# Prefix sums of squares taken from token rows, and the second query tile ahead of the prefix

## The edit

The whole prefix is fetched once more as seven tiles of 128 tokens with tokens on partitions. ScalarE squares each tile with a running sum, which gives one sum per partition; it takes Ln and Exp of the 128x7 sums. VectorE multiplies the identity with them to seven diagonals, TensorE multiplies ones with the diagonals, which puts each token's factor on every partition, and VectorE copies the results to `rstd`. The own piece keeps its old way. The squares and sums of the two prefix pieces in the old layout are gone. The second query tile is loaded and multiplied ahead of the prefix, with five filler products around it where nine were; the third and the fourth are multiplied inside `x0`, and the row tiles are loaded ahead of the third one's weights.

```diff
@@ -205,8 +205,13 @@
 
         o_kT = top[0]
         kT = take("kT", [P, PT, HEADS * DK], F32)
-        sq = [at("sq0", [P, KT, HALF], F32, o_own), at("sq1", [P, KT, HALF], F32, o_kT), at("sq2", [P, KT, HALF], F32, o_own)]
-        assert KT * HALF * 4 <= KT * 4 * OWN * 4
+        sq = at("sq", [P, KT, OWN], F32, o_own)
+        norm_rows = (at("nrows0", [P, 4, D], F32, o_own), at("nrows1", [P, 3, D], F32, o_kT))
+        assert 4 * 4096 <= KT * 4 * OWN * 4 - 4 * OWN
+        row_sum, row_norm = tiny[:, 0, 0:PT], tiny[:, 1, 0:PT]
+
+        def norm_row(tt):
+            return norm_rows[0][:, tt, :] if tt < 4 else norm_rows[1][:, tt - 4, :]
         lev = [at(f"lev{n}", [P, HEADS * OWN + HEADS * B8 * 12], F32, o_kT + 5440 * n) for n in range(2)]
         att = at("att", [P, HEADS, CHUNK], F32, o_kT + 5440 * 2)
         attq = at("attq", [P, HEADS, QUAD], F32, o_kT + 5440 * 2 + 2048)
@@ -270,6 +275,7 @@
         dec = take("dec", [P, TOK], F32)
         xraw = [at("xraw0", [P, KT, OWN], F32, o_lru + 28672), at("xraw1", [P, KT, HALF], F32, o_lru),
                 at("xraw2", [P, KT, HALF], F32, o_lru + 14336)]
+        diag = at("diag", [P, PT, P], F32, o_lru)
         lraw = at("lraw", [P, 8, KT, P], F32, o_lru)
         assert 8 * 4096 <= top[0] - o_lru and 28672 + 4352 <= top[0] - o_lru
 
@@ -299,7 +305,7 @@
         s = {n: sem(n) for n in (
 
             "vec_in", "const_in", "mask_in", "aw_in", "wa2_in", "eps_ok", "tiny_ok", "dvec_ok", "aw_hi", "aw_lo",
-            "xg_ok", "xn_ok", "x_hi", "x_lo", "sq_own", "sq_act", "ssq_ok", "tree", "ms_done", "rms_ok", "rstd_ok",
+            "xg_ok", "xn_ok", "x_hi", "x_lo", "sq_own", "sq_act", "ssq_ok", "tree", "ms_done", "rms_ok", "rstd_ok", "diag_ok",
             "alo_done", "alo_f_ok", "alo_hi", "alo_lo",
 
             "hi_ok", "lo_ok", "job_done", "q_ok", "z_tanh", "silu_ok", "gate_ok",
@@ -407,16 +413,20 @@
             load(0)
             sp.dma_start(araw[:, :, :], t["w_low_rank"]).then_inc(s["aw_in"], 16)
             load(1)
+            load(2)
             for j in (1, 2):
                 for part in range(4):
                     load_x(j, part)
-            load(2)
-            load(3)
             load(4)
-            sp.dma_start(wa2_raw[:, :], t["w_a2"]).then_inc(s["wa2_in"], 16)
-            load_gates(0)
             for dst, name in ((ident[:, :], "ident"), (starts[:, :], "starts")):
                 sp.dma_start(dst, t[name]).then_inc(s["const_in"], 16)
+            sp.wait_ge(s["ssq_ok"], 1)
+            for tt in range(PT):
+                sp.wait_ge(s["x_hi"], x_split(1 + tt // 4, 2 * (tt % 4) + 1))
+                sp.dma_start(norm_row(tt), t["x_rows"][tt]).then_inc(s_x[1 + tt], 16)
+            sp.dma_start(wa2_raw[:, :], t["w_a2"]).then_inc(s["wa2_in"], 16)
+            load(3)
+            load_gates(0)
             for m in range(5, N_V):
                 load(m)
                 if LOADS[m][0] == "z" and LOADS[m][1] != "g" and int(LOADS[m][1]) > 1:
@@ -611,12 +621,15 @@
                                         start=(k == 0 and r == 0), stop=(k == KT - 1 and r == 1))
                 return ins
 
-            def square_sums(j):
-                pe.wait_ge(s["ssq_ok"], j + 1)
-                if j > 0:
-                    pe.wait_ge(s["rms_ok"], j)
-                dst = ps[:, 7, 0:PIECE[j].stop - PIECE[j].start]
-                pe.matmul(dst, ones[:, :], rstd[:, PIECE[j]], start=True, stop=True).then_inc(s["ms_done"], 1)
+            def square_sums():
+                pe.wait_ge(s["ssq_ok"], 1)
+                pe.matmul(ps[:, 7, 0:OWN], ones[:, :], rstd[:, PRE:TOK], start=True, stop=True).then_inc(s["ms_done"], 1)
+
+            def spread_norms():
+                pe.wait_ge(s["diag_ok"], 1)
+                pe.wait_ge(s["k_free"], 2)
+                pe.matmul(ps[:, 7, :], ones[:, :], diag[:, 0:4, :].rearrange("p a n -> p (a n)"), start=True, stop=True)
+                pe.matmul(ps[:, A + 2, 0:3 * P], ones[:, :], diag[:, 4:7, :].rearrange("p a n -> p (a n)"), start=True, stop=True).then_inc(s["ms_done"], 1)
 
 
             pe.wait_ge(s["eps_ok"], 1)
@@ -625,10 +638,13 @@
                 pe.matmul(ps[:, 5, 0:P], ones[:, :], ones[:, :], start=True, stop=True)
             pe.wait_ge(s["xg_ok"], 1)
             q_tile(0)
-            square_sums(0)
+            square_sums()
             pe.wait_ge(s["aw_lo"], 1)
             low_rank(0)
-            for i in range(9):
+            for i in range(3):
+                pe.matmul(ps[:, A + 2, 0:P], ones[:, :], ones[:, :], start=True, stop=True)
+            q_tile(1)
+            for i in range(2):
                 pe.matmul(ps[:, A + 2, 0:P], ones[:, :], ones[:, :], start=True, stop=True)
             pe.wait_ge(s["lo_ok"], 1)
             for j in (1, 2):
@@ -638,11 +654,7 @@
                         lr.then_inc(s["alo_done"], 1)
                     k0 = third("K0", j - 1, j, [k])
             k0.then_inc(s["k0_thirds"], 1)
-            q_tile(1)
             third("K0", 2).then_inc(s["job_done"], 1)
-            square_sums(1)
-            q_tile(2)
-            square_sums(2)
 
             for h in range(HEADS):
                 i0, i1 = 2 * h, 2 * h + 1
@@ -665,9 +677,12 @@
                     pe.wait_ge(s["lo_ok"], 2)
                     pe.wait_ge(s["k_free"], 1)
                     third("x0", 0)
-                    pe.wait_ge(s["rms_ok"], 3)
+                    third("x0", 1, ks=range(2))
+                    spread_norms()
+                    third("x0", 1, ks=range(2, KT))
+                    q_tile(2)
+                    pe.wait_ge(s["rstd_ok"], 1)
                     q_tile(3)
-                    third("x0", 1)
                     pe.wait_ge(s["alo_lo"], 1)
                     pe.wait_ge(s["aw_lo"], 2)
                     decay_logits(0)
@@ -918,25 +933,16 @@
                     act.wait_ge(s["job_done"], job(SPLITS[n - HL]) + 1)
                 act.activation(whi[:, n % HL], tile_at(m), ACT.Copy).then_inc(s["hi_ok"], 1)
 
-            def log_rms(j):
-                act.wait_ge(s["ms_done"], j + 1)
-                dst = rstd[:, PIECE[j]]
-                act.activation(dst, ps[:, 7, 0:dst.shape[1]], ACT.Ln, scale=1.0 / D, bias=eps[:, :]).then_inc(s["rms_ok"], 1)
-
-            def square(j, half):
-                tiles = slice(4 * half, 4 * half + 4)
-                act.wait_ge(x_landed(j, 4 * half), 16)
-                act.wait_ge(x_landed(j, 4 * half + 2), 16)
-                if j == 2:
-                    act.wait_ge(s["ssq_ok"], 1)
-                act.activation(sq[j][:, tiles, :], xraw[j][:, tiles, :], ACT.Square).then_inc(s["sq_act"], 1)
+            def square_row(tt):
+                act.wait_ge(s_x[1 + tt], 32)
+                act.activation(norm_row(tt), norm_row(tt), ACT.Square, accum_out=row_sum[:, tt:tt + 1]).then_inc(s["sq_act"], 1)
 
             act.wait_ge(s["vec_in"], 16)
             act.activation(tiny[:, 0, :], vec[:, :, R_LAM], ACT.Abs).then_inc(s["tiny_ok"], 1)
             act.wait_ge(s["tiny_ok"], 1)
             act.activation(tiny[:, 0, :], tiny[:, 0, :], ACT.Exp, scale=-1.0).then_inc(s["tiny_ok"], 1)
             act.wait_ge(s_x[0], 16)
-            act.activation(sq[0][:, :, 0:OWN], xraw[0][:, :, :], ACT.Square).then_inc(s["sq_own"], 1)
+            act.activation(sq[:, :, :], xraw[0][:, :, :], ACT.Square).then_inc(s["sq_own"], 1)
             act.wait_ge(s["xg_ok"], 1)
             act.activation(piece_of(0, 0), xg[:, :, :], ACT.Copy).then_inc(s["x_hi"], 1)
             act.wait_ge(s["aw_in"], 16)
@@ -944,21 +950,21 @@
             weight_hi("K0")
             x_hi(1, 0)
             x_hi(1, 1)
-            square(1, 0)
             x_hi(2, 0)
             x_hi(2, 1)
-            square(1, 1)
-            square(2, 0)
-            square(2, 1)
             weight_hi("x0")
+            act.wait_ge(s["eps_ok"], 1)
+            act.wait_ge(s["ms_done"], 1)
+            act.activation(rstd[:, PRE:TOK], ps[:, 7, 0:OWN], ACT.Ln, scale=1.0 / D, bias=eps[:, :]).then_inc(s["rms_ok"], 1)
+            for tt in range(PT):
+                square_row(tt)
+            act.wait_ge(s["sq_act"], PT)
+            act.activation(row_norm, row_sum, ACT.Ln, scale=1.0 / D, bias=eps[:, :]).then_inc(s["rms_ok"], 1)
+            act.wait_ge(s["rms_ok"], 2)
+            act.activation(row_norm, row_norm, ACT.Exp, scale=-0.5).then_inc(s["rms_ok"], 1)
+            act.activation(rstd[:, PRE:TOK], rstd[:, PRE:TOK], ACT.Exp, scale=-0.5).then_inc(s["rms_ok"], 1)
             act.wait_ge(s["wa2_in"], 16)
             act.activation(wa2[:, :], wa2_raw[:, :], ACT.Copy).then_inc(s["aw_hi"], 1)
-            act.wait_ge(s["eps_ok"], 1)
-            log_rms(0)
-            log_rms(1)
-            log_rms(2)
-            act.wait_ge(s["rms_ok"], 3)
-            act.activation(rstd[:, :], rstd[:, :], ACT.Exp, scale=-0.5).then_inc(s["rstd_ok"], 1)
 
             act.wait_ge(s["alo_f_ok"], 1)
```

(46 more changed lines are left out.)

## The program it belongs to

```python
def rms_norm(x, g):
    y = x * lax.rsqrt(jnp.mean(x * x, axis=-1, keepdims=True) + EPS)
    return y * g

xn = rms_norm(x, norm_g)                      # tokens x 1024
proj = jnp.einsum('btd,dn->btn', xn, w_in)    # x_lru, z, q, k, v, z_gla, a_lo, gates
# a_lo -> forget gates; x_lru -> convolution, gates, recurrence; q, k, v -> chunked attention
```

## The kernel as it stood

| what | value |
|---|---|
| time, median of 3 | 399.81 us |
| profiled execution: its time, span of the slowest core | 400.23 us, 398.5 us |
| spans of the 8 cores | 392.3 to 398.5 us |
| granted TensorE clock, cores 0, 1, 4, 5 | 0.964 to 0.966 |
| granted TensorE clock, cores 2, 3, 6, 7 | 0.941 to 0.943 |
| TensorE busy | 387.5 us (97%) |
| VectorE, ScalarE, GpSimd busy | 263.0, 205.0, 80.3 us |
| DMA | 54.50 MB, mean 137 GB/s |

### Its profile

How to read it: one execution, slowest core, us unless ns; L and a number is a source line. 1 busy time by engine, 2 the same in 40 slices (tenths; PEclk the granted TensorE clock), 3 DMA queues, 4 the chain that set the end, 5 groups by cost and what they waited for, 6 DMA issues and landing times.

```text
span 398.5 us, 6567 instructions; the slowest of 8 cores (392.3 to 398.5 us)
## 1 busy us (share of the span) xinstructions
PE 387.5 (97%) x2687; PEld 366.6 (92%) x2687; DVE 263.0 (66%) x431; ACT 205.0 (51%) x262; POOL 80.3 (20%) x51
## 2 busy tenths in 40 slices
PE   6999999999999999999999999999999999999993
PEld 6889999999999999999999999987888789899992
DVE  5886765566948457857648678999997762253213
ACT  4794572269582179662199533886634442300031
POOL 0000304210550200731002710598000002000021
PEclk9998898988998899998999999999999999889897
DMA  7992245125318015325104046374354913988201
GB/s 198 310 324 77 100 145 187 42 65 173 105 17 262 0 54 172 107 73 205 53 16 158 2 129 202 105 217 154 88 183 111 323 49 106 324 267 238 73 2 56
DMA packets 20670, 54.50 MB, mean 137 GB/s; under 512 B 2368, under 2 KB 7360, under 8 KB 20640
## 3 DMA queue, kind: packets, MB, share of 16 engines
q1 hardware_dynamic: 20640, 54.08, 44.0%
HBM read 52.44 MB, written 1.64 MB: 136 GB/s over the span
## 4 chain that ended last, share of the span: by engine, by line
PE 78%; ACT 7%; POOL 5%; DVE 5%; issue 2%; DMA 1%; DVEq 0%; SPq 0%; ACTq 0%; POOLq 0%
PE ps L558 25%; PE ps L526 16%; PE ps L528 15%; PE ps L527 15%; POOL xa L488 3%; POOL rowhl L492 3%; PE ps L610 2%; DMA xraw<-in_x_own 1%; DVE ti L1441 1%; ACT tr L1024 1%; ACT xcs L1007 1%; PE ps L802 1%; ACT L1017 1%; ACT L1047 1%; DVE ti L1430 1%
## 5 line engine op out<-in xcount | busy, mean ns | idle before, releaser
L526 PE MATMUL ps<-xa,whi 128*128 128x344 f32 x288 | 96.2, 334 | 0.0
L528 PE MATMUL ps<-xa,wlo 128*128 128x344 f32 x288 | 94.8, 329 | 0.0
L527 PE MATMUL ps<-xa,whi 128*128 128x344 f32 x288 | 94.8, 329 | 0.0
L558 PE MATMUL ps<-xn,raw 128*128 128x136 f32 x512 | 63.7, 283 | 0.0
L558 PEld LDWEIGHTS ps<-xn,raw 128*128 128x128 f32 x512 | 62.7, 194 | 0.1
L526 PEld LDWEIGHTS ps<-xa,whi 128*128 128x128 f32 x288 | 57.3, 199 | 1.8 <-issue 0.2
L527 PEld LDWEIGHTS ps<-xa,whi 128*128 128x128 f32 x288 | 57.3, 199 | 0.5 <-issue 0.2
L528 PEld LDWEIGHTS ps<-xa,wlo 128*128 128x128 f32 x288 | 57.2, 199 | 0.0
L468 POOL TENSOR_TENSOR wlo<-raw,whi 128x1024 fp32r<-128x1024 f32 x10 | 25.6, 2564 | 115.4 <-ACT whi L919 115.4
L1402 DVE SCALAR_TENSOR_TENSOR xc<-xbuf,vec,xc 128x1024 f32<-128x1024 f32 (+1 forms) x48 | 34.8, 793 | 0.0
L558 PE MATMUL ps<-own,lraw 128*128 128x136 f32 x176 | 23.5, 300 | 0.0
(11 more groups left out here) (263 smaller groups left out, 790.6 us busy)
## 6 DMA issues: line engine op xcount, KB each, us to landing
raw<-in_w_tiles SPq DMA_DIRECT2D x58, 512.0 KB, 6.6
lraw<-in_w_tiles SPq DMA_DIRECT2D x14, 512.0 KB, 11.1
xraw<-in_x_prefix SPq DMA_DIRECT2D x8, 448.0 KB, 11.5
rowraw<-in_x_rows SPq DMA_DIRECT2D x14, 256.0 KB, 4.0
raw<-in_w_values SPq DMA_DIRECT2D x5, 512.0 KB, 5.6
lraw<-in_w_values SPq DMA_DIRECT2D x3, 512.0 KB, 6.4
graw<-in_w_gates SPq DMA_DIRECT2D x8, 128.0 KB, 3.3
xraw<-in_x_own SPq DMA_DIRECT2D x1, 544.0 KB, 6.0
```

The lines of the kernel that those rows point to most:

```text
L526: pe.matmul(dst, wh, mh, start=first, stop=False, skip_group_check=skip)
L527: pe.matmul(dst, wh, ml, start=False, stop=False, skip_group_check=skip)
L528: return pe.matmul(dst, wl, mh, start=False, stop=last, skip_group_check=skip)
L558: ins = pe.matmul(ps[:, bank, c0:c0 + OWN], w[:, k, :], operand[:, k, :], start=k == 0, stop=k == KT - 1)
```

## Expected

The prediction took TensorE as the bound where the change acts. A wait of nearly 4 us for the diagonals swallows the saved fillers and ends x0 0.6 to 2.7 us late; taking 1.5 us gave 401.3 us, range 399.2 to 403.5.

## Measured

Change in run time: +1.6%.

| what | before | after |
|---|---|---|
| time, median | 400.92 us (10 runs) | 407.12 us (9 runs) |
| ratio after to before | | 1.0155, 95% interval 1.0124 to 1.0186 |
| profiled execution: time, span of the slowest core | 400.23, 398.5 us (core 3) | 407.78, 406.0 us (core 7) |
| spans by core, 0 to 7 | 392.9 392.3 397.4 398.5 392.7 393.0 395.5 396.6 | 397.4 401.9 399.1 402.7 397.4 402.2 400.0 406.0 |
| TensorE busy, slowest core | 387.5 us | 387.7 us |

The account below looks back on a forecast made before the run.

Parts of the forecast that it names:

- The first wait: Before the products with diagonals: row tiles land near 38.3 us, diagonals ready near 42.3, TensorE stands for nearly 4 us.
- What TensorE does after a wait: Remaining stretch to the end of x0: 11.7 us at full clock to 13.8 at the old; x0 0.6 to 2.7 late.
- Later weight tiles come later but have some microseconds to spare: Stretches after x0: they keep the delay, and later-arriving weight tiles have some microseconds to spare; no further wait was priced.
- The way to the other side: Idle stretch gives TensorE full clock there and longer afterwards, repaying the wait: about 398.3 us; faster by over 0.3% given 0.14.
- four filler products fewer: Around the second query tile and prefix: four 128-column fillers go, saving about 0.9 us, which the wait for the diagonals swallows.

## Afterwards

### Why the prediction was wrong

The change fetches the prefix once more as token rows, behind all other loads, and takes the per-token factors from them. The forecast was a slowdown of 1.5 us to 401.3 us, at most 403.5; it measured 407.12 against 400.92. **The main cause is that TensorE stands idle twice, 3.1 to 4.2 us for the diagonals at about 39 us and 0.8 to 5.0 us for the weights of gb0 before 62 to 68 us, and after the long waits runs at half clock for some microseconds.** The three cores whose second wait was 3.8 to 5.0 us had spans 9.2 to 9.6 us longer than before; the five with 0.8 to 1.9 us, 1.7 to 4.7. With both waits removed (rows cut to 128 channels, which leaves out seven eighths of each sum, and one load moved behind another) the ratio to the kernel before is 0.998 (0.997 to 0.999); with only one of them removed it stays at 1.017 to 1.018. Unedited, on another chip with the same time for the kernel before, the change was 3.1 and 4.0% slower in two executions. Why the second wait is long in some cores and short in others is open.

**The first wait: right.** The forecast worked out that the last prefix piece lands at 24.7 us, that the rows follow until 38.3, that the diagonals are ready near 42.3, and that TensorE waits nearly 4 us. Measured in core 7: 24.8, 38.8, 43.0 and 3.9. With row tiles of 128 channels, which are fetched and squared faster, the wait was gone. The transfer has the larger part: ScalarE stood idle 2.9 us for rows, and without that some 1.0 us of TensorE's wait would be left, by estimate. One link of the chain is a table load of 1.28 us between logarithm and exponential. The Trainium skill ("ScalarE: Activation LUTs", Table sets: the hidden batching unit) has a set with both functions, for which one load would do. The trace differs, and it decides: a load stands before each of the two functions, at 27.15 and at 40.34 us in core 7.

**What TensorE does after a wait: wrong.** The step took the remaining stretch to the end of `x0` as 11.7 us at full clock to 13.8 at the old one, so that `x0` would end at 54.0 to 56.1. It ended at 57.2 in core 7 and at 57.6 in core 3, of which the forecast spoke. Two things were off. At full clock the stretch takes 12.5 us, as the kernel without waits shows. And in the changed kernel it took 14.2 to 15.3 us (and 12.6 us in the one core, on another chip, that kept its clock), for the clock did not recover over the wait, it fell: the 512-column product with diagonals took 2.07 us there, and 1.02 us in the kernel with short rows, where TensorE had not stood still. In the slowest core of the unedited change on that other chip the granted clock was 0.58 to 0.74 in the windows of 5 us that hold the end of a wait or follow it, between the 1.2 GHz level (0.50) and full speed. The Trainium skill ("TensorE: Matmul & The Clock Gate", HAM oscillation) states this as a rule, that a TensorE waiting for a transfer falls to half clock and pays again when it resumes; the traces agree for most of the long waits: in 14 of 16 cores of two executions the 384-column product behind the first wait took 1.4 to 1.5 us and not 0.81. In the profiled execution there a core with waits of 3.5 and 1.7 us kept its clock and had a span of 389.9 us, and one with waits of 4.1 and 3.3 us lost it behind both and had 396.7.

**"Later weight tiles come later but have some microseconds to spare": wrong, and the largest miss.** It looked at when each tile is needed, not at what stands ahead of it in the queue. The third query tile was moved behind the products with diagonals, so it ended at 51 us where it had ended near 37.5. Its slot carries `ga0`; `x1` is issued behind it; GpSimd makes the low part of `x1` before it frees the gate buffer; the second gate load waits for that; and `gb0` waits behind the gate load though its own slot is free. In core 7 `gb0`'s weights were issued at 62.5 us and landed at 67.9, and TensorE was there at 63.9. Moving the gate load behind `gb0` removed the wait in all eight cores. Left alone, without the first wait, this second one made the kernel 1.8% slower.

**The way to the other side, that idle time is paid back by clock: partly so, too little.** On the first chip, whose clock before was 0.94 to 0.97, core 0 waited 5.7 us, had `x0` end 4.5 us late (52.0 to 56.5) and finished only 4.5 us late in spite of the second wait, its mean clock up from 0.965 to 0.971. Core 7 got nothing back that is seen: `x0` ended 4.2 us late, the second wait added 4.0, and it finished 9.4 us late, its clock 0.941 before and 0.942 after. Where the kernel before is granted over 0.99, the change was 12 to 15 us slower and not 6. That the clock limit of the first chip is what hides the difference fits these numbers; no run separates it from other differences between chips. The Trainium skill ("TensorE: Matmul & The Clock Gate", Seeing it yourself) names a limit of 13/16 for dense products on three or more cores of a die. The 0.81 that the kernel before was granted from 40 to 45 us on the first chip agrees; the kernel without waits, measured elsewhere, had a mean of 0.994 and more on all eight cores, which does not.

**That four filler products fewer are worth about 0.9 us: less is seen.** The price that the forecast names, 1.09 us for 448 columns, would give 1.2 us for their 512 columns, and not 0.9. The kernel without waits was 0.65 us under the kernel before by the ratio; the kernel before with the query tile moved and the four fillers gone, and nothing else changed, had a ratio of 1.0008 (0.9998 to 1.0019), no difference.

### What to carry to other kernels

When work is moved back on one engine, follow the buffer that it frees through the in-order queue: the load that takes the buffer, each load behind it, and each wait that stands in the queue between them. Price an idle stretch of TensorE of 4 to 5 us as the stretch plus 2 to 3 us for the half clock behind it, where the chip grants nearly full clock. With such a wait alone the cores ended 7.2 us late in the mean for 4.6 us of the first wait, and 7.0 to 7.6 us late for 4.6 to 5.1 us of the second. A late transfer is cheap when other products stand ahead of its first use: with the same bytes, the use moved behind 4.7 us of products (18 of `x0` and a query tile) and the gate load behind `gb0`, the loss fell to 0.3%.

### What the runs showed of the hardware

- Waits of like length did not end alike: behind 3.5 us the 512-column product took 1.12 us, behind 4.0 us 1.40 in one core (the 384-column product after it 1.49, against 0.81 at full clock, so the clock fell only then), behind 4.1 us 2.08, all in one execution of the change; and in the window with the end of a wait of 3.3 us the clock was 0.58, with that of a wait of 1.7 us full. In the kernel with short rows a whole window of 5 us, 3.2 us of it busy, was at 0.50.
- The same kernel before takes 400.9 us at a granted clock of 0.94 to 0.97 on one chip and 386.4 us at over 0.99 on the two chips of the experiments, 3.6% less. The same change cost 1.6% on the first and 3.1 and 4.0% in two executions on one of the others.
- A squaring of 128x1024 with a running sum is two instructions on ScalarE, 1.06 us and 0.19 us for the read of the sum.
